# A transformer layer with sparse attention and experts: modulation chunks moved next to the attention, top-k of the sample in four segments, two attention heads a step, one GLA norm

**Trace summary.** The page is one execution under the profiler, slowest core; times in us unless marked ns, Lnnn a source line. Parts: engine busy times, 40 slices in busy tenths (PEclk is TensorE's granted clock), DMA queues, the critical chain, the costliest instruction groups (busy, mean ns, idle before and its releaser), DMA issues.

```text
span 1709.4 us, 38137 instructions
## 1 busy us (share of the span) xinstructions
PE 1532.8 (90%) x15840; PEld 727.0 (43%) x15840; DVE 782.5 (46%) x1771; ACT 231.5 (14%) x560; POOL 274.7 (16%) x392
## 2 busy tenths in 40 slices
PE   2998889778998399999999999999999999999944
PEld 2664654455655333433434433333333333333312
DVE  1459998443335633534424335325325335335327
ACT  2141214534322100000000000000000000000101
POOL 1023202200020011121121211211211211211231
PEclk8798999765698599999999999999999999999957
DMA  9235547400074679999999999999999999997983
GB/s 350 89 115 206 197 149 236 92 1 7 1 283 165 272 280 416 420 419 419 420 419 419 420 419 419 419 419 420 419 419 420 418 420 419 419 419 328 366 283 150
DMA packets 88801, 528.70 MB, mean 309 GB/s; under 512 B 20522, under 2 KB 25788, under 8 KB 63404
## 3 DMA queue, kind: packets, MB, share of 16 engines
q1 hardware_dynamic: 55848, 466.51, 66.7%
q0 software_dynamic: 26320, 52.64, 9.4%
q10 hardware_dynamic: 6580, 8.84, 1.6%
HBM read 499.91 MB, written 27.89 MB: 309 GB/s over the span
## 4 chain that ended last, share of the span: by engine, by line
PE 64%; DMA 24%; DVE 5%; ACT 3%; issue 2%; POOL 1%; ACTq 1%; SPq 0%; DVEq 0%; POOLq 0%
PE psum L1687 22%; DMA down_w<-in_w_down 20%; PE psum L1694 19%; PE psum L1517 5%; PE psum L1655 3%; PE psum L1621 2%; PE psum L1525 2%; PE psum L1636 2%; DMA front_ring<-in_w_in 1%; PE psum L1629 1%; PE psum L1496 1%; PE psum L1742 1%; DMA raw_ring<-in_b_mod 1%; PE psum L1470 1%; PE psum L1609 1%
## 5 line engine op out<-in xcount | busy, mean ns | idle before, releaser
L1694 PE MATMUL psum<-down_w,expert_work 128*32 128x256 f32 x6208 | 348.7, 382 | 22.6 <-DMA down_w<-in_w_down 22.0
L1687 PE MATMUL psum<-gu_even,expert_work 128*32 128x512 f32 x3136 | 341.7, 595 | 10.2 <-DVE expert_work L1186 8.9
L1687 PE MATMUL psum<-gu_odd,expert_work 128*32 128x512 f32 x3072 | 332.6, 592 | 0.0
L1191 DVE TENSOR_TENSOR expert_work<-psum,expert_work 128x512 f32<-128x512 f32 x97 | 64.3, 663 | 504.1 <-PE psum L1687 504.1
L1694 PEld LDWEIGHTS psum<-down_w,expert_work 128*32 128x32 f32 x6208 | 200.9, 110 | 184.0 <-issue 32.2
L1687 PEld LDWEIGHTS psum<-gu_even,expert_work 128*32 128x32 f32 x3136 | 103.1, 110 | 238.5 <-issue 233.9
L1433 POOL DMA_DIRECT2D ys_dram<-expert_work x97 | 70.2, 724 | 821.9 <-DVE expert_work L1206 812.6
L1687 PEld LDWEIGHTS psum<-gu_odd,expert_work 128*32 128x32 f32 x3072 | 101.2, 110 | 221.5 <-issue 218.8
L796 ACT ACTIVATE expert_work<-expert_work 128x256 f32<-128x256 f32 x97 | 40.4, 417 | 982.6 <-DVE expert_work L1193 982.6
L1517 PE MATMUL psum<-front_ring,work 128*128 128x512 f32 (+2 forms) x320 | 115.9, 523 | 0.0
L1427 POOL DMA_INDIRECT expert_work<-h_dram,keep x100 | 98.5, 985 | 49.6 <-POOL keep L1423 26.5
(11 more groups left out here) (311 smaller groups left out, 1250.9 us busy)
## 6 DMA issues: line engine op xcount, KB each, us to landing
gu_even<-in_w_gate_up SPq DMA_DIRECT2D x68, 2048.0 KB, 21.8
down_w<-in_w_down SPq DMA_DIRECT2D x66, 2048.0 KB, 18.8
gu_odd<-in_w_gate_up SPq DMA_DIRECT2D x64, 2048.0 KB, 22.7
front_ring<-in_w_mod SPq DMA_DIRECT2D x12, 2048.0 KB
...
```

Source lines behind the costliest of these rows:

```text
L1191: v.tensor_tensor(gu_s[g_], psum[:, g_, :], bias_b[:, 0:2 * QW], ALU.add).then_inc(gu_added, 1)
L1687: last = mm(psum[GT * u:GT * u + GT, g_, :], lhsT=xT[:, g_, k, :], rhs=w[:, :, u * QW:(u + 1) * QW], start=(k == 0), stop=(k == KD - 1))
L1694: last = mm(down_sum(g_)[GT * u:GT * u + GT, :], lhsT=actT[g_][:, k, :], rhs=dn_slot(c)[:, k % 4, u * QW:(u + 1) * QW], start=(k == 0), st ...
```

**Timings so far.**

- median of 3 runs: 1709.5 us (1708.84 to 1710.19)
- profiled execution, its own time: 1711.11 us
- its span: 1709.4 us
- busy: PE, PEld, DVE, ACT, POOL: 1532.8, 727.0, 782.5, 231.5, 274.7 us
- HBM: 499.91 MB read, 27.89 MB written, 309 GB/s over the span
- mean granted TensorE clock: 0.911 of full speed

**Computes.**

```python
mod = silu(c) @ w_mod + b_mod                  # 6 x 1024 columns; the final one: 2 x 1024
h = rms_norm(x, g_mix) * (1 + scale1) + shift1
qa, ka, va, qi, ki, wi, qg, kg, vg, lr, rg = split(h @ w_in)
# group A: indexer scores choose the keys of each query
iscore = einsum('bqh,bqhl->bql', wi, relu(einsum('bqhd,bld->bqhl', qi, ki_all)))
_, sel = top_k(iscore, k)                      # k = 128 of up to 512 (prompt), 256 of 1056 (sample)
p = softmax(where(valid, q @ k[sel] * hd ** -0.5, -inf))   # 8 heads, 2 kv heads
oa = p @ v[sel]
# group B: gated linear attention (GLA), 4 heads, then a norm of each head
ob = rms_norm(gla(qg, kg, vg, gate(lr), state), g_out) * silu(rg)
x = x + gate1 * (concat(oa, ob) @ w_out)
h = rms_norm(x, g_ffn) * (1 + scale2) + shift2
x = x + gate2 * experts(h)                     # top 4 of 32 experts
y = rms_norm(x, g_final) * (1 + scale_f) + shift_f
```

**Modification.**

- The twelve late modulation chunks leave the places between the projections. They are loaded after the last chunk of `w_in`, and one is multiplied in each of the first twelve attention units. All biases are loaded once into 64 rows, and a column of the identity picks one; the products write 32 rows for each quarter of a chunk, and are copied from PSUM by one instruction instead of four. The store to DRAM is issued by GpSimd.
- The sample's indexer scores are laid out in four segments of 264 keys on 4 x 32 partitions. Each segment is sorted whole (33 rounds over 128 x 264), two of the four with the opposite sign, and the sorted lists are merged. The rounds of all tiles are spread over the job list; those of the last prompt tile go into the attention.
- A prompt unit of the attention holds two heads, one from each group of four, which use different halves of the partitions; 16 units instead of 32. The product with the values makes 64 columns for each head, not 128. Two GLA jobs follow every unit.
- The GLA norm is made once for all tiles (`NORM_VAR`, `NORM_USE`), and the GLA outputs wait for it in `vg`.
- The loads of tables and caches move from ScalarE's queue to SyncE's, the squares of `x` ahead of the jobs, and the clearing of unused expert rows to right after the transposes of `x`.

```diff
 def front_chunks():
 
-    c, m = [("mod", n) for n in range(4)], 4
-    for x, more in (("qi", 2), ("kv", 3), ("qa", 3), ("qkg", 2), ("vg", 2), ("rg", 0)):
-        c += [(x, 0)] + [("mod", m + n) for n in range(more)]
-        m += more
+    c = [("mod", n) for n in range(EARLY_MODS)]
+    c += [(x, 0) for x in ("qi", "kv", "qa", "qkg", "vg", "rg")]
+    c += [("mod", n) for n in range(EARLY_MODS, MODS)]
     return c + [("out", 0), ("out", 1)]
+
...
+
+def top_k_plan():
+
+    plan = {}
+
+    def after(step, *atoms):
+        plan.setdefault(step, []).extend(atoms)
+
+    rounds = [(SAMPLE, i) for i in range(SEG // 8)]
+    after(("idx", SAMPLE, NIH - 1), (SAMPLE, "begin"), *rounds[:2])
+    for n, t in enumerate(range(1, SAMPLE)):
+        after(("qi", t), *rounds[2 + 5 * n:7 + 5 * n])
+    after(("kv", SAMPLE), *rounds[17:], (SAMPLE, "merge"), (SAMPLE, "ties"), (0, "all"))
+    rounds = [(1, i) for i in range(TOPK_PROMPT // 8)]
+    for n, (t, h) in enumerate((t, h) for t in (2, 3) for h in range(NIH)):
+        after(("idx", t, h), *rounds[2 * n:2 * n + 2])
+    after(("idx", 3, NIH - 1), (1, "ties"), *((2, i) for i in range(TOPK_PROMPT // 8)), (2, "ties"))
+    rounds = [(3, i) for i in range(TOPK_PROMPT // 8)]
+    after(("z", 1), *rounds[:4])
+    for n, u in enumerate(UNITS[:6]):
+        after(("pT", *u), *rounds[4 + 2 * n:6 + 2 * n])
+    after(("pT", *UNITS[6]), (3, "ties"))
+    return plan
...
 def steps():
     s = [("c",)]
...
-    s += [("qi", t) for t in ORDER]
-    s += [("qiT", t) for t in ORDER]
-    s += [("cacheT", i) for i in range(PAST // P)]
-    s += [("mod", 4), ("mod", 5)]
-    for t in ORDER:
-        for h in range(NIH):
-            s.append(("idx", t, h))
-            if t == SAMPLE:
-                s.append(("idxnew", t, h))
-    s += [("kv", t) for t in ORDER] + [("lr",), ("mod", 6), ("mod", 7), ("mod", 8)]
-    s += [("qa", t) for t in ORDER] + [("mod", 9), ("mod", 10), ("mod", 11)]
-    s += [("qaT", t) for t in ORDER]
-    s += [("qkg", j) for j in range(4)] + [("mod", 12), ("mod", 13)]
-    s += [("vg", t) for t in ORDER] + [("mod", 14), ("mod", 15)]
+    s += [("kidxT", i) for i in range(2)]
+    s += [("qi", SAMPLE), ("qi", 0), ("qiT", SAMPLE)]
+    s += [("idx", SAMPLE, h) for h in range(NIH)]
+    s += [("qi", t) for t in range(1, SAMPLE)]
+    s += [("kv", t) for t in ORDER] + [("lr",)]
+    s += [("qiT", t) for t in range(SAMPLE)]
+    s += [("qa", SAMPLE), ("qa", 0)]
+    s += [("idx", t, h) for t in range(1, SAMPLE) for h in range(NIH)]
+    s += [("qa", t) for t in range(1, SAMPLE)]
+    s += [("qaT", t) for t in ORDER] + [("ckT",)]
+    s += [("qkg", j) for j in range(4)]
+    s += [("vg", t) for t in ORDER]
     s += [("z", j) for j in range(2)]
     s += [("rg", t) for t in ORDER]
     s += [("kd", t) for t in range(T)]
+    late = [("mod", n) for n in range(EARLY_MODS, MODS)]
     gla = []
...
-        pace = 2 if u < 4 else 1
-        s += gla[:pace]
-        gla = gla[pace:]
+        s += gla[:2] + late[:1]
+        gla, late = gla[2:], late[1:]
         if u >= 3:
             s.append(("pv", *UNITS[u - 3]))
-    assert not gla
+    assert not gla and not late
...
+            sp.dma_start(bias64[0:48, :], a["b_mod"][0].rearrange("(m n) -> m n", n=P)).then_inc(bias_rows_in, 16)
+            sp.dma_start(bias64[48:64, :], a["b_mod_final"].rearrange("(m n) -> m n", n=P)).then_inc(bias_rows_in, 16)
...
-                if c[0] == "mod":
-                    m = c[1]
-                    b = a["b_mod"][0, m * CW:(m + 1) * CW] if m < 12 else a["b_mod_final"][(m - 12) * CW:(m - 11) * CW]
-                    if m == 0:
-                        sp.wait_ge(bias_clear, 1)
-                    if m == EARLY_MODS:
-                        filled(sp, JOB[("cacheT", 7)])
-                    sp.dma_start((bmod if m < EARLY_MODS else bmod2)[s][0:1, :], b.unsqueeze(0)).then_inc(loaded[s], 16)
+                if c == ("mod", 3):
+                    sp.dma_start(ckidx, a["cache_kidx"][0, 0].rearrange("(t p) n -> p t n", p=P)).then_inc(kidx_in, 16)
+                if c == ("qi", 0):
+                    sp.dma_start(cs[0:DEC, 4, :], a["rope"][SEQ:NTOK]).then_inc(tabs_in, 16)
+                    sp.dma_start(cs[:, 0:4, :], a["rope"][0:SEQ].rearrange("(t p) n -> p t n", p=P)).then_inc(tabs_in, 16)
+                    sp.dma_start(wgate[0:16, :], a["gla_w_gate"][0]).then_inc(tabs_in, 16)
+                    sp.dma_start(gout_b, a["gla_g_out"].to_broadcast([P, DV])).then_inc(tabs_in, 16)
+                if c == ("kv", 0):
+                    sp.dma_start(ck, a["cache_k"][0, 0].rearrange("(t p) g n -> p t (g n)", p=P)).then_inc(cache_in, 16)
+                    sp.dma_start(Vs[:, 0:8, :], a["cache_v"][0, 0].rearrange("(t p) g n -> p t (g n)", p=P)).then_inc(cache_in, 16)
...
-                    for q in range(4):
-                        ins = sc.activation(modrow[t % 2][0:2, q * P:(q + 1) * P], bank(j)[32 * q:32 * q + 2, 0:P], ACT.Copy)
-                    order(ins)
+                    if 2 <= t < EARLY_MODS + 2:
+                        filled(act_e, JOB[("modT", t - 2)])
+                    if t >= EARLY_MODS + 2:
+                        act_e.wait_ge(mod_stored[t % 2], 32 * ((t - EARLY_MODS) // 2))
+                    order(sc.activation(modrow[t % 2], bank(j)[:, 0:P], ACT.Copy))
                     note(act_e, done)
                     note(act_e, mod_copied)
...
+                elif kind == "idx":
                     filled(act_e, j)
                     if kt >= 2:
                         act_e.wait_ge(rel_used, kt - 1)
-                    n = min(NKEYS[t], 1024) if kind == "idx" else DEC
-                    sc.activation(rel[kt % 2][0:R, 0:n], group(j)[0:R, 0:n], ACT.Relu).then_inc(done, 1)
+                    n = SEG if t == SAMPLE else NKEYS[t]
+                    sc.activation(rel[kt % 2][:, 0:n], bank(j)[:, 0:n], ACT.Relu).then_inc(done, 1)
...
                     sc.activation(kdn[0:R, t, :], bank(j)[0:R, 0:256], ACT.Copy).then_inc(done, 1)
                 elif kind == "gi":
                     filled(act_e, j)
-                    act_e.wait_ge(o_done, t)
+                    act_e.wait_ge(o_sum, t)
                     sc.activation(ot[0:R, :].rearrange("p (j b n) -> p b j n", b=2, j=2),
                                   group(j)[0:R, :].rearrange("p (b j n) -> p b j n", b=2, j=4)[:, :, 0:2, :],
                                   ACT.Copy).then_inc(done, 1)
                 elif kind == "go":
                     act_e.wait_ge(o_sum, t + 1)
                     for h in range(NBH):
-                        order(sc.activation(gT2[0:R, 0:DV], ot[0:R, h * DV:(h + 1) * DV], ACT.Square,
-                                            accum_out=ss4[0:R, h:h + 1]))
+                        order(sc.activation(gT2[0:R, 0:DV], vg[0:R, t, h * DV:(h + 1) * DV], ACT.Square,
+                                            accum_out=ss4[0:R, NBH * t + h:NBH * t + h + 1]))
                     note(act_e, o_sq)
-                    act_e.wait_ge(o_var, t + 1)
-                    sc.activation(rr4[0:R, :], vv4[0:R, :], ACT.Sqrt).then_inc(o_sqrt, 1)
                 elif kind in ("pT", "pTnew") and t == SAMPLE:
...
-            def top_k(t):
+            def top_k(t, part):
 
 
                 R, n = ROWS[t], NKEYS[t]
                 k = TOPK_SAMPLE if t == SAMPLE else TOPK_PROMPT
-                s_, w = score[t][0:R, :], twork[0:R, 0:n]
-                if n <= k:
...
-                    if i < k // 8 - 1:
-                        order(v.match_replace(w, m8[0:R, :], src, NEG))
-                above, at_, cnt = w, prefix[0:R, 0:n], cgt[0:R, :]
-                order(v.tensor_scalar(above, s_, m8[0:R, 7:8], 0.0, ALU.is_gt, ALU.add, accum_out=cnt))
-                order(v.tensor_scalar(s_, s_, m8[0:R, 7:8], None, ALU.is_equal))
-                order(v.tensor_scalar(cnt, cnt, -1.0, float(k), ALU.mult, ALU.add))
-                order(v.tensor_tensor_scan(at_, s_, s_, 0.0, ALU.add, ALU.max))
-                order(v.scalar_tensor_tensor(out=s_, in0=at_, scalar=cnt, in1=s_, op0=ALU.is_le, op1=ALU.mult))
-                order(v.tensor_tensor(s_, s_, above, ALU.add))
-                v.tensor_scalar(s_, s_, -MASKED, MASKED, ALU.mult, ALU.add).then_inc(masks_made, 1)
+                elif part == "begin":
+                    order(v.tensor_scalar(work_q, quad, sign, None, ALU.mult))
+                elif part == "merge":
+                    half, both = slice(0, 2 * DEC), slice(0, k)
+                    upper, x, y = work_q[half, both], merged[half, both], sorted_q[half, both]
+                    order(v.tensor_scalar(upper, sorted_q[2 * DEC:4 * DEC, SEG - k:SEG], -1.0, None, ALU.mult))
+                    order(v.tensor_tensor(x, y, upper, ALU.max))
+                    order(v.tensor_scalar(x[DEC:2 * DEC], x[DEC:2 * DEC], -1.0, None, ALU.mult))
+                    d = k // 2
+                    while d >= 1:
```

(149 more changed lines are left out.)

223 lines of the change are left out of this document (118 added, 105 removed).

**Predicted.** Up to 600 us the kernel was taken as bound by TensorE, following the job list in order. Savings of 65 + 5 + 25 = 95 us, less 10 for new waits, made 85 us less: 1,624 us, range 1,580 to 1,665.

**Outcome.** The edit saved 5.8% of the run time.

The kernel takes 1610.8 us (median of 4 runs, 1609.4 to 1611.7) against 1709.2 us in the same comparison: 98.4 us less, a ratio of 0.9424 with a 95% interval of 0.9408 to 0.9440.

What follows compares the result with a forecast made beforehand.

Steps and rivals of the forecast that it cites:

- 65 us saved in the projections: Projections: twelve chunks leaving save some 38 us, and waits for data of 12.5, 8.5 and 8.9 us go with them.
- 10 given back: Taken off the 95 us sum: 10 us for new waits where VectorE's rounds stand ahead of ropes and evictions.
- The chunks' cost, 38 us and 30 us of waits: Projections: twelve chunks cost about 31 us, with biases and weight loads some 38; chain waits of 12.5, 8.5, 8.9 us go.
- The selection: VectorE's rounds over 1,056 scores (maxima 38.7 us, replacements as much) shrink to a quarter in length and should not become the limit.
- The attention, 25 us less: Attention of about 161 us: 20 us longer at a low clock or about 45 us shorter at full; 25 us shorter taken.
- Two heads a unit, 35 us less: Attention: halved columns of the value products (42.8 us) and overlapping score products of two heads save some 35 us.
- The norm, part of 10 us: Attention: fewer hand-overs and one norm instead of five remove perhaps 10 of the 22 idle us.
- The start, 5 us: At the start of the kernel, moving loads may give 5 us more.
- The way to the other side: Rounds in VectorE's list delay evictions; TensorE idles at half clock through projections and attention: 1,735 us; slower overall given 0.06.

**Why the prediction was right.**

The forecast was 1,624 us in a range of 1,580 to 1,665, from 65 us saved in the projections, 5 at the start, 25 in the attention and 10 given back. The measured 1610.8 us lie in it; the sum was 85 us and came to 98.4. That it came so near is in part luck, since the terms missed in opposite directions: the projections gave less than forecast (47.3 us where 65 less 10 were expected), the attention and the start more (41.6 and 13.4 us, not 25 and 5). Two steps failed: half the columns did not halve the products with the values, and TensorE had not waited for weights and biases for 30 us but for 19.7. A third was left out: what the sample's long rounds would cost once the chunks were gone.

**The main cause.** In the two profiled executions the front part became 102 us shorter, in three places: 13.4 us at the start, 47.3 us in the projections, 41.6 us in the attention; the experts behind it kept their 1,109 us. The largest single part is the place of the twelve late modulation chunks. With them alone put back between the projections the kernel took 1651.5 us, 40.8 more: the projections grew by 49.9 us, and the attention gave back only 8.5 us although 25 us of products left it. In the projections their products (26.3 us) and 33.1 us of waits for weights stood in TensorE's way; in the attention the DMA engines had been idle, and the products kept TensorE's clock up (0.88 with them, 0.72 without). The sample's selection in four short segments is worth nearly as much: with it alone put back the kernel took 37.8 us more.

**The chunks' cost, 38 us and 30 us of waits.** The mechanism was right, but both terms were too large: the forecast took 65 us from the projections for them, and putting them back cost 49.9 us there. Twelve chunks are 12 x 1.95 us at the full clock and 26.8 us by the trace of the kernel before, and with some 6 us of bias products not 38. The forecast took the mean of all sixteen, of which the first four run at the lower clock for the most part, and added a guess for biases and weight loads; the weight loads run beside the products. The 30 us of waits were pieces of the chain of waits; TensorE's own waits for these loads were 19.7 us in the kernel before (10.4 for the biases, 9.3 for `w_in`), and new waits took the place of most of them: its idle time in the projections fell by 5.8 us only (28.6 to 22.8), its busy time by 41.5 us.

**The selection.** The forecast said that the shortened rounds would not become the limit, and took off 10 us for VectorE's work ahead of the ropes. That was about right: TensorE waits for 12.0 us at the indexer's scores, where it waited for 3.4 us before. What it did not price is the selection left long beside projections without chunks. The trace of before showed how near that limit was: VectorE was busy for 211 of 264 us, beside TensorE's 235. With the selection alone put back over 1,056 scores the kernel took 1648.6 us, 37.8 more; with both it and the chunks put back only 54.6 more, not 78.6. The two stand in part side by side. In the new order of jobs the projections took 280.8 us with both put back; 255.5 us with the chunks moved out and the long rounds, 266.5 us with the chunks in and the short rounds, and 216.6 us with both parts of the change. So in this order moving the chunks alone saves 25.3 us there, the short rounds alone 14.3 us, and both together 64.2 us. Against the 263.9 us of before the two kernels with one part each are 8.4 us shorter and 2.6 us longer, but they differ from it in the order of the jobs too. A quarter of the row length was also not a quarter of the time but 0.35 (435 ns against 1,249 ns), with one round more and 10 us for the merge.

**The attention, 25 us less.** It came to 41.6 us less. The forecast weighed a low clock (20 us longer) against a full one (45 us shorter) and took a value between them; the trace shows 0.88, nearly the second. TensorE's clock has two levels, 1.2 and 2.4 GHz. Before, it stood at the lower one for most of the stage (0.60 on average). After, it rises behind the first chunk, stays at the upper one through all the others and 17 us beyond the last, and falls between 350 and 355 us, after TensorE stood idle for 1.2 and 2.0 us in two stretches of 5 us. Idle time in sum does not tell the clock: with the chunks put back and one head a unit TensorE was idle for only 6.3 of 142.9 us, at 0.59. Which waits held the clock down in the kernel before is not shown. The Trainium skill says in "TensorE: Matmul & The Clock Gate", Part 1, that the clock gate goes by how busy the array has been recently; by that rule work put into gaps pays for itself in part, and the trace agrees: 25 us of chunk products cost 8.5 us.

**Two heads a unit, 35 us less.** With one head a unit again and all else kept the kernel took 1627.7 us, 16.9 more. The forecast said that half the columns halve the products with the values, which cost 42.8 us, and that two heads' score products overlap. The first half of this failed: with one head these products took 28.0 us, with two 24.5, 311 ns each with 64 columns and 314 ns with 128. Their fall from 42.8 us comes from the clock for the most part. The overlap carried the gain: 30.1 us of score products became 13.5. The forecast also reckoned with times at the low clock. There its size is nearly right, though by another way than it said: without the chunks the second head is worth 32.3 us of the stage, and the score products fall by 25.9 us (42.7 to 16.8). With the chunks the clock is high either way, and some 40% of the gain is gone. Savings at the low clock and a rise of the clock are not to be added.

**The norm, part of 10 us.** One norm for all tiles was undervalued. The idle time of TensorE in the stage fell by 11.2 us as forecast (20.8 to 9.6), but with the norm alone made tile by tile again the kernel took 1631.0 us, 20.2 more: 11.1 us of idle time and 9.9 us of the same work at a lower clock.

**The start, 5 us.** It was 13.4 us. In the kernel before TensorE waited for 13.25 us for the copy of the third chunk, which stood on ScalarE behind the squares of `x` and the issue of seven loads. All its waits for such copies fell from 17.5 to 6.5 us, and it was busy for 2.5 us less. That is read from the traces; it was not tried alone.

**The way to the other side.** The forecast feared that rounds woven into VectorE's list would idle TensorE and give 1,735 us. The mechanism exists (a wait of 45.5 us with the long rounds) but not at this size: even so the kernel took 1648.6 us.

The parts put back alone cost 40.8, 37.8, 20.2 and 16.9 us, 115.7 in all, and the start is 13.4 us more, against 98.4 us measured. Chunks and selection overlap by 24.0 us (78.6 less 54.6), and heads and chunks together cost 11.7 us more than their sum, so 116.8 us are accounted for, 18.4 more than were gained. Most of that is in the projections: with chunks and selection both put back they take 280.8 us, 16.9 more than the 263.9 of before. What is left of the change there is above all the new order of the jobs, with other places for the loads and chunk products that write 32 rows instead of 2. Two waits of TensorE are longer: 16.6 us at the indexer's scores, whose ropes now stand behind the sample's rounds, where the kernel before waited for 3.4 us, and 32.2 us for weights, where it waited for 19.7 us for weights and biases. So these parts together are a cost, which the shorter rounds outweigh; none of them was undone alone, so which of them makes it stays open.
